# Taps and products of a feed-forward pair moved behind the combinations of the step in VectorE's order

### What is the reference?

```python
def conv_ffn(h, p):                       # first block
    u = dwconv(h @ p['w_up'], p['ffn_conv']) + p['ffn_conv_b']
    val, gate = jnp.split(u, 2, axis=-1)
    return (val * jax.nn.silu(gate)) @ p['w_down']

# second block
up = centred_dwconv(h2 @ w_up[l], conv_w_ffn[l], conv_b_ffn[l])
a, v = jnp.split(up, 2, axis=-1)
ffn_out = (jax.nn.gelu(a) * v) @ w_down[l]
```

### What does the change do?

VectorE now does the combination of a step before any tap, and each part of a pair one or two steps later than before: gate taps two steps after P4, the value's first outer tap two, its last three and the product four steps after P3. ScalarE does the centre taps one step after P4 and P3, behind the high half of a weight, and the gate's function three steps after P4. What is left of the last pair goes into the first four steps of the down projection. The load of the meta tokens is issued once the last P2 is done, and not after the last step.

```diff
--- before.py
+++ after.py
@@ -2223,6 +2223,9 @@
         pool.dma_start(self.g_part[0][:, r0:r1, :],
                        self.k.g_dram[r0:r1, :, 0:PART].rearrange("n p c -> p n c")).then_inc(self.first_landed[j], 16)
 
+    def load_early(self, pool):
+        pass
+
     def load_part(self, pool, p):
         pool.dma_start(self.g_part[p % 2][:, :, :],
                        self.k.g_dram[:, :, self.cols(p)].rearrange("n p c -> p n c")).then_inc(self.part_landed[p], 16)
@@ -2402,6 +2405,8 @@
             p, n = divmod(i, KF)
             if i + 2 < self.total:
                 self.high(act, i + 2)
+            if i in self.up.last_scalar:
+                self.up.last_scalar[i]()
             self.scalar_slice(act, p, n)
             if n == KF - 1:
                 self.keep_scalar(act, p)
@@ -2412,6 +2417,8 @@
             self.vector_slice(dve, p, n)
             if i + 2 < self.total:
                 self.split(dve, i + 2)
+            if i in self.up.last_vector:
+                self.up.last_vector[i]()
             if n == KF - 1:
                 self.vector_end(dve, p)
                 self.keep_vector(dve, p)
@@ -2754,10 +2761,13 @@
         for i in range(self.total):
             self.load(sp, i)
 
+    def load_early(self, pool):
+        pool.wait_ge(*self.up.acc_done.at(self.up.p2_free))
+        pool.dma_start(self.m_rows[0:META, :], self.k.ins["meta_tokens_2"]).then_inc(self.meta["landed"], 16)
+
     def gpsimd(self, pool):
         s = self.meta
         pool.wait_ge(*self.up.acc_done.at(self.up.steps))
-        pool.dma_start(self.m_rows[0:META, :], self.k.ins["meta_tokens_2"]).then_inc(s["landed"], 16)
         self.load_part(pool, 1)
         pool.wait_ge(s["kept"], 1)
         pool.dma_start(self.k.x2_dram.rearrange("k p n -> p k n")[:, :, 0:META], self.m_x[:, :, :]).then_inc(s["stored"], 16)
@@ -3307,7 +3317,7 @@
     index = {(st[0], st[1]): s for s, st in enumerate(steps) if st[0] != "O"}
     early = lambda s: 2 * UNITS <= s < 2 * UNITS + 2 * QUEUE
     first_late = 2 * UNITS + 2 * QUEUE
-    late_at = {i: index["P3", i - 1] + 1 if i else first_late for i in range(KF)}
+    behind = lambda kind, d, s: next((i for i in range(KF) if index[kind, i] + d == s), None)
     RAWS = 10
     tiles = [(*st, "all") for st in steps[:2 * UNITS]] + [(*steps[s], "early") for s in range(2 * UNITS, first_late)]
     tiles += [(what, i, "late") for i in range(KF) for what in ("A11", "S1", "S3", "A12", "A22")]
@@ -3510,6 +3520,8 @@
         for m in range(KF):
             if m + 2 < KF:
                 add_blocks(pool, m + 2)
+            if m == KF - 1:
+                after.load_early(pool)
             pool.wait_ge(*g_ready.at(m + 1))
             pool.dma_start(k.g_dram[m], uv[:, :]).then_inc(g_stored.sem, 16)
             if m >= FIRST_ROWS:
@@ -3748,8 +3760,10 @@
                 chain(a, e)
             if first_late <= s < first_late + 3:
                 round_turns(TURNS[2 + s - first_late])
-            if s >= first_late and i and s == late_at[i]:
-                activate(i - 1)
+            for action, last, d in ((centre_gate, "P4", 1), (centre_val, "P3", 1), (activate, "P4", 3)):
+                j = behind(last, d, s)
+                if j is not None:
+                    action(j)
             if kind == "O":
                 if steps[s][2]:
                     act.wait_ge(*acc_done.at(s + 1))
@@ -3758,11 +3772,7 @@
                 keep_p1(s)
             elif kind == "P2":
                 keep_c11(s)
-            elif kind == "P4":
-                centre_gate(i)
-            elif kind == "P3":
-                centre_val(i)
-        activate(KF - 1)
+        up.last_scalar = {0: lambda: centre_val(KF - 1), 1: lambda: activate(KF - 1)}
         after.scalar(act)
 
     def vector(dve):
@@ -3895,11 +3905,12 @@
             tap(i, True, 0)
             tap(i, True, 2).then_inc(tapped_g.sem, 1)
 
-        def val_tap(i, q):
+        def first_val_tap(i):
             dve.wait_ge(*centred_v.at(i + 1))
-            last = tap(i, False, q)
-            if q == 2:
-                last.then_inc(tapped_v.sem, 1)
+            tap(i, False, 0)
+
+        def last_val_tap(i):
+            tap(i, False, 2).then_inc(tapped_v.sem, 1)
 
         def product(i):
             dve.wait_ge(*activated.at(i + 1))
@@ -3914,21 +3925,12 @@
                 weight_low(dve, s)
         for s in range(STEPS):
             kind, i = steps[s][0:2]
-            at = s - late_at[i] if s >= first_late else None
             if before and s < KD:
                 before.merged_low(dve, 1, s)
-            if at == 1 and i:
-                val_tap(i - 1, 2)
-            elif at == 2 and i:
-                product(i - 1)
             if s + 3 < STEPS:
                 weight_low(dve, s + 3)
             elif s + 3 < STEPS + 2:
                 after.split(dve, s + 3 - STEPS)
-            if at == 0 and i:
-                val_tap(i - 1, 0)
-            elif kind == "P3":
-                gate_taps(i)
             if 2 <= s <= 2 * UNITS and s % 2 == 0 and (s // 2 - 1) % KD:
                 a, m = divmod(s // 2 - 1, KD)
                 dve.drain()
@@ -3941,9 +3943,12 @@
                 low_turns(TURNS[2 + s - first_late])
             if s >= first_late:
                 take(s)
-        val_tap(KF - 1, 0)
-        val_tap(KF - 1, 2)
-        product(KF - 1)
+            for action, last, d in ((gate_taps, "P4", 2), (first_val_tap, "P3", 2), (last_val_tap, "P3", 3), (product, "P3", 4)):
+                j = behind(last, d, s)
+                if j is not None:
+                    action(j)
+        up.last_vector = {0: lambda: gate_taps(KF - 1), 1: lambda: first_val_tap(KF - 1), 2: lambda: last_val_tap(KF - 1),
+                          3: lambda: product(KF - 1)}
         after.vector(dve)
 
     made = Engines()
```

### What does the profiler show before the change?

One profiled execution on the slowest core, in us unless ns is written; L12 is line 12 of the kernel. 1 busy time (PEld: TensorE's weight loads), 2 busy tenths in 40 slices (PEclk: granted clock), 3 DMA queues, 4 the chain that ended last, 5 costly groups with the idle time before them and its releaser, 6 DMA issues.

```text
span 3630.7 us, 73105 instructions
## 1 busy us (share of the span) xinstructions
PE 3383.2 (93%) x30711; PEld 3056.4 (84%) x30711; DVE 2333.9 (64%) x3705; ACT 1581.6 (44%) x2735; POOL 299.1 (8%) x423
## 2 busy tenths in 40 slices
PE   7999899999989989888898999999999988899999
PEld 4787679888877867666678999899999988898999
DVE  5477768787747746777776785232225777777666
ACT  4566654444327745433334564111124433334454
POOL 2000000000000001111110111000001111111110
PEclk9999999999879999999999999999999999999999
DMA  6233452323222135455545764111115455554775
GB/s 241 78 126 121 138 192 89 105 82 115 77 63 63 42 93 159 93 114 120 127 114 181 264 220 153 30 33 44 47 47 161 114 110 118 118 133 107 266 243 163
DMA packets 400352, 444.99 MB, mean 123 GB/s; under 512 B 20083, under 2 KB 327766, under 8 KB 400024
## 3 DMA queue, kind: packets, MB, share of 16 engines
q1 hardware_dynamic: 323592, 318.04, 28.4%
q0 software_dynamic: 76432, 122.26, 13.6%
HBM read 357.29 MB, written 82.94 MB: 121 GB/s over the span
## 4 chain that ended last, share of the span: by engine, by line
PE 38%; DVE 13%; DVEq 4%; issue 4%; ACT 3%; DMA 2%; ACTq 0%; POOL 0%
PE psum L2846 4%; PE psum L2847 4%; PE psum L2848 4%; PE psum L3623 4%; PE psum L3625 4%; PE psum L3624 4%; PE psum L2369 4%; PE psum L2371 4%; PE psum L2370 4%; DVE mix_u_val L3889 3%; DVE mix_u_gate L3889 2%; DVE mix_w_split L3455 2%; ACT mix_w_split L3450 2%; DVEq L3469 2%; DMA down_w_raw<-in_w_down 1%
## 5 line engine op out<-in xcount | busy, mean ns | idle before, releaser
L2235 DVE TENSOR_TENSOR down_w_lo<-down_w_raw,down_w_hi 128x1024 fp32r<-128x1024 f32 x228 | 270.4, 1186 | 439.1 <-ACT down_w_hi L2209 437.0
L2209 ACT ACTIVATE down_w_hi<-down_w_raw 128x1024 fp32r<-128x1024 f32 x228 | 234.7, 1029 | 566.9 <-PE psum L2848 328.4
L3455 DVE TENSOR_TENSOR mix_w_split<-mix_w_raw,mix_w_split 128x512 fp32r<-128x512 f32 x372 | 255.9, 689 | 286.3 <-ACT mix_w_split L3450 286.2
L2369 PE MATMUL psum<-down_ghi,down_w_hi 128*128 128x256 f32 x1408 | 403.1, 286 | 13.9 <-DVE down_glo L2240 13.7
L2371 PE MATMUL psum<-down_glo,down_w_hi 128*128 128x256 f32 x1408 | 398.3, 283 | 0.0
L2370 PE MATMUL psum<-down_ghi,down_w_lo 128*128 128x256 f32 x1408 | 398.1, 283 | 0.0
L3623 PE MATMUL psum<-mix_t_hi,mix_w_split 128*128 128x258 f32 (+1 forms) x1056 | 344.7, 326 | 31.9 <-DVE mix_w_split L3455 28.0
L3450 ACT ACTIVATE mix_w_split<-mix_w_raw 128x512 fp32r<-128x512 f32 x372 | 227.4, 623 | 329.3 <-DVE mix_w_raw L3471 236.0
L3624 PE MATMUL psum<-mix_t_hi,mix_w_split 128*128 128x258 f32 (+1 forms) x1056 | 339.0, 321 | 0.0
L3625 PE MATMUL psum<-mix_t_lo,mix_w_split 128*128 128x258 f32 (+1 forms) x1056 | 338.8, 321 | 0.0
L2369 PEld LDWEIGHTS psum<-down_ghi,down_w_hi 128*128 128x128 f32 x1408 | 270.1, 192 | 16.0 <-DVE down_glo L2240 15.5
(11 more groups left out here) (499 smaller groups left out, 8495.3 us busy)
## 6 DMA issues: line engine op xcount, KB each, us to landing
down_w_raw<-in_w_down SPq DMA_DIRECT2D x176, 512.0 KB, 4.3
mix_w_raw<-in_w_up SPq DMA_DIRECT2D x252, 256.0 KB, 3.9
mix_w_raw<-in_w_up POOLq DMA_DIRECT2D x88, 256.0 KB, 7.0
g_scratch<-mix_u_val POOLq DMA_DIRECT2D x44, 512.0 KB, 4.1
down_w_raw<-in_w_in SPq DMA_DIRECT2D x36, 512.0 KB, 4.0
down_g_part<-g_scratch POOLq DMA_DIRECT2D x6, 2816.0 KB, 16.8
rw_operands<-step_set SPq DMA_DIRECT2D x16, 1024.0 KB, 6.3
mod_w<-in_w_mod POOLq DMA_DIRECT2D x32, 512.0 KB, 5.8
```

What stands on the lines that cost most here:

```text
L2235: last = self.nc.vector.tensor_tensor(self.lo[s][:, 0:w], self.raw[s][:, 0:w], self.hi[s][:, 0:w].bitcast(F32), ALU.subtract)
L2369: nc.tensor.matmul(out, w_hi[:, w], g_hi[:, :], start=(n == 0 and c % 2 == 0), stop=False, skip_group_check=True)
L3455: nc.vector.tensor_tensor(ring[s % 4][:, 1, :], raw[tile(s) % RAWS][:, :], ring[s % 4][:, 0, :].bitcast(F32), ALU.subtract).then_inc(w_low ...
```

### How fast was the old version?

| | us |
|---|---|
| median of three runs | 3629.73 |
| profiled execution, its time | 3632.43 |
| profiled execution, its span | 3630.7 |
| TensorE busy | 3383.2 (93%) |
| VectorE busy | 2333.9 (64%) |
| ScalarE busy | 1581.6 (44%) |

### What was expected?

It took TensorE, fed by VectorE, as the bound. Taking 55 us off the two main waits, 9 us off the down projections and 2 us off the meta wait gave 3629.7 - 66 = 3564 us, range 3537 to 3597 us.

### Did it help?

Faster: a run takes 3.3% less time than it did.

The changed kernel took 3506.01 us, the median of four runs, beside 3629.41 us before: a ratio of 0.967 (95% interval 0.9633 to 0.9707), 123 us less. The forecast was 3564 us, with a range that ended at 3537 us.

The account below looks back on a forecast made before the run.

Parts of the forecast that it names:

- the reason given for the waits: In the late steps, a product of 1.23 us stands ahead of a weight's low half and of the P5 combination.
- The row that the prediction used: In the late steps, a product of 1.23 us stands ahead of P5's combination, and P3 starts 1.29 us late for it.
- The ceiling: In the late steps, only 55 of 95.8 us go: 227 us of VectorE work in some 280 leaves little slack.
- The small terms: At the two down projections 9 us of waits go, and 2 us of the wait for the meta tokens.
- The way to the other side: Later tap and product delay ScalarE's centre taps and next high half, about 1 us per pair: about 3660 us; slower 0.04.

### Why was the prediction wrong?

**The main cause.** The gain comes from ScalarE's order, not from VectorE's. TensorE needs of each weight a high half, made by ScalarE, and a low half, which VectorE makes from the high one. In the kernel before, ScalarE did the centre tap of a finished row in the step of P4 or P3, ahead of the next weight's high half. The tap waits for VectorE's combination, and VectorE's next low half waits for that high half, so twice in each of 21 of a block's 22 pairs VectorE stood still for 1.83 us: one tap of 1.24 us and one high half of 0.61 us. VectorE's waits for high halves made 85.9 us in the late steps of the first block, 77 of them in these 42 round trips, and VectorE was busy 340.6 of 451.8 us there; its delay then reached TensorE as late low halves and late combinations. With nothing but the two centre taps moved behind the high half, the kernel before fell from 3633.67 to 3530.79 us (ratio 0.9724), VectorE's waits for high halves in that stretch from 85.9 to 19.0 us, and TensorE's two main waits, for low halves and for the combination of P5, whose bank P3 needs, from 95.8 to 21.3 us. With only the gate's tap moved it took 3590.5 us.

**The step that failed: the reason given for the waits.** The prediction put them down to VectorE's order: a product and taps ahead of a low half and of a combination. It named the other half of the change in a few words, that the high half no longer stands behind a centre tap, and gave it no term in its sum. Alone, that part was worth 103 us, so that the kernel became faster, as forecast, is owed mainly to it and not to the reason given. With only ScalarE's order put back in the changed kernel, and VectorE's new order kept, it took 3645.71 us, a little slower than before (ratio 1.0031, 1.0014 to 1.0048), and VectorE's waits for high halves rose to 97.5 us. The row that the prediction used, a product of 1.23 us ahead of a combination for which P3 then waited 1.29 us, is true; but it shows only who was last in that step. VectorE was two steps late by then: that combination, P5's, began at 1637.86 us, when TensorE had gone through P4 and the next pair's P1, whose first matmul itself had waited for VectorE.

```profile
1634.33 0.50 PE L3623 MATMUL psum<-mix_h,mix_w_split 128*128 128x512 f32 x1 [1.11 <-DVE mix_w_split L3455]
...
1637.86 0.69 DVE L3879 TENSOR_TENSOR mix_x_gate<-mix_x_gate,psum 128x512 f32<-128x512 f32 x1
```

With the two taps moved and that product left ahead of the combination, the waits for P5's combination fell from 40.1 us in 30 to 10.0 us in 7: what had made it late were mainly VectorE's waits for ScalarE. On top of ScalarE's order VectorE's order brings some 6 us in the late steps of the first block (401 us without it, 395 with it).

**The ceiling was false.** The prediction took 55 us off the 95.8 us of the two main waits, since 227 us of VectorE's work in some 280 us of steps, with its drains, would leave little slack. After the change 229.8 us of such work fit into 263.5 us in the first block,

```profile
1471.50:1735.00 263.50, 259.52 (x1091) 207.26 (x1092) 229.76 (x304) 118.50 (x167) 47.08 (x44) 0.98 0.57 132
```

and the late steps as a whole ran with VectorE busy 85% and 84% and TensorE idle for only 4.0 and 2.6 us in the two blocks. That VectorE was the limit was right; that its busy time was what limited it was not. What could go was its own waiting, 86 us in each block, for which the prediction had no term. The two main waits fell by 78.0 us, and not by 55.

**A stall costs more than its row.** The late steps lost 105.0 us and TensorE's idle time in them only 77.9 (46.8 and 37.6 down to 4.0 and 2.6, rounded); the other 27 us were counted as busy. Matmuls overlap: in a running stretch they start 0.233 us apart though each lasts 0.39 us. Around one wait of the kernel before,

```profile
1637.01 0.40 PE L3625 MATMUL psum<-mix_h,mix_w_split 128*128 128x512 f32 x1
1638.69 0.47 PE L3623 MATMUL psum<-mix_b_hi,mix_w_split 128*128 128x512 f32 x1 [1.29 <-DVE mix_x_gate L3879]
1639.01 0.39 PE L3624 MATMUL psum<-mix_b_hi,mix_w_split 128*128 128x512 f32 x1
```

two intervals that should make 0.47 us make 2.00, so 1.53 us are lost where the row says 1.29. The two main waits made 98 stalls in the program before and 6 after; at 0.24 us each the 92 between them left out some 22 us, an estimate from this one place, near the 27 us seen. The Trainium skill says, in "Perfetto Trace Analysis", section "Identifying the Most-Contended Engine", that matmul busy time is no good measure of how close TensorE is to its limit, because matmuls are pipelined, and that the busy share of weight loads is better. This case agrees on the matmuls: their busy time in the late steps went from 815.0 to 787.8 us with the same work, while the loads were busy 710.5 us before and 709.7 after. It agrees only in part on the loads: after the change their share is 79% in the first block and 99% in the second, though TensorE idles about 1% in both; in the first block a load of 0.19 us stands against matmuls that start 0.233 us apart.

**The small terms were too low by some 6 us.** For the two down projections and the meta tokens 11 us were taken off; the traces show 17.5 us less in the two stages. With the last pair and the meta load put back the kernel took 3530.76 us, a ratio of 0.97 to the kernel before beside 0.967, with intervals that overlap.

**The way to the other side did not happen.** It was that the later tap and product would make ScalarE's centre taps wait for the store of the pair before, and hold up the next high half. In the changed kernel the value's centre tap waits for the store only 1.5 us in three waits in the first block. The gate's does wait for the product, 26.1 us in seven waits, but it now stands behind the high half, and TensorE idles 4.0 us there. With ScalarE's order put back the tap stands ahead of the high half and waits for the product 30.3 us in that block, and that is the kernel that was slower than before.

**What stays open.** The medians of the kernel before differ by 6 us between the three sets of runs (3629.41, 3635.75 and 3633.67 us); parts of the gain below some 10 us, VectorE's order and the meta load among them, are read from traces and not settled by times.

### What carries over to other kernels?

When an engine that looks like the limit is busy only three quarters of the stretch, read what that engine itself waits for before its order is blamed: here the wait was a loop of two engines, each holding in its queue what the other needed next. In the order of a helper engine, put the instruction whose result another engine needs soon ahead of the one that waits for that engine's newest result; here moving two instructions of a pair behind it was worth 2.8%. And price a stall of pipelined matmuls by the distance of their starts, not by the idle row.

### What did the runs show of the hardware?

In these traces ScalarE and VectorE go through their instructions in the program's order, waits included, and that makes the loop: ScalarE's high half (0.61 us), which uses nothing of that combination, stood behind a tap that waited 1.54 us for it. The Trainium skill states in "PSUM — Partial Sum Buffer", section "Engine vs sequencer instructions", that the queues of ScalarE and VectorE are strict first in, first out; the traces agree, as the wait of 1.83 us on VectorE is the two ScalarE instructions of 1.24 and 0.61 us, one behind the other. The size was not expected: 1.83 us, twice a pair in 21 pairs of each block, came to 103 us of 3634.
